# Loading 256 tokens: each of two transfers fills 64 partitions with whole 16 KB rows, instead of 128 partitions with 8 KB of each row

**Profiler page.** The page is one execution under the profiler, slowest core; times in us unless marked ns, Lnnn a source line. Parts: engine busy times, 40 slices in busy tenths (PEclk is TensorE's granted clock), DMA queues, the critical chain, the costliest instruction groups (busy, mean ns, idle before and its releaser), DMA issues.

```text
span 712.1 us, 8796 instructions; the slowest of 8 cores (698.4 to 712.1 us)
## 1 busy us (share of the span) xinstructions
PE 598.7 (84%) x3012; PEld 410.7 (58%) x3012; DVE 591.1 (83%) x880; ACT 452.0 (63%) x629; POOL 121.3 (17%) x95
## 2 busy tenths in 40 slices
PE   2799899999888989999888998998759789892555
PEld 1667688778656756679764455443336774392320
DVE  3899798898998999889769888888789898689800
ACT  2777977686868888978778777787646841041000
POOL 1000000010010000000010000000074584488610
PEclk9999999999999999999879888999979658787697
DMA  8999999999999999999999999999999999899992
GB/s 256 338 312 341 344 338 343 328 340 344 340 341 327 322 345 343 344 331 338 339 336 348 328 338 341 341 344 331 335 336 344 342 315 334 291 331 338 340 319 110
DMA packets 34220, 233.10 MB, mean 327 GB/s; under 512 B 5650, under 2 KB 5666, under 8 KB 5866
## 3 DMA queue, kind: packets, MB, share of 16 engines
q1 hardware_dynamic: 24048, 174.34, 72.4%
q0 software_dynamic: 9968, 58.13, 24.3%
q10 hardware_dynamic: 160, 0.07, 0.1%
HBM read 245.97 MB, written 0.26 MB: 346 GB/s over the span
## 4 chain that ended last, share of the span: by engine, by line
PE 37%; DMA 25%; DVE 24%; issue 6%; ACT 6%; DVEq 0%; POOLq 0%; SPq 0%; POOL 0%; ACTq 0%
DMA raw<-in_units 14%; DVE wlo L1371 10%; PE PS L880 6%; DMA raw<-in_expert_u,eidx 5%; PE PS L881 5%; PE PS L890 4%; DMA gx<-in_expert_v,vidx 4%; PE PS L891 4%; ACT whi L536 3%; PE PS L935 3%; PE PS L1294 2%; PE PS L875 2%; DVE raw L1731 2%; PE PS L877 2%; PE PS L876 2%
## 5 line engine op out<-in xcount | busy, mean ns | idle before, releaser
L1371 DVE TENSOR_TENSOR wlo<-raw,whi 128x1024 fp32r<-128x1024 f32 x328 | 389.7, 1234 | 38.6 <-ACT whi L536 18.5
L536 ACT ACTIVATE whi<-raw 128x1024 fp32r<-128x1024 f32 x328 | 333.8, 1053 | 100.4 <-DMA raw<-in_units 30.5
L880 PE MATMUL PS<-whi,xt 128*128 128x512 f32 x288 | 122.2, 424 | 10.8 <-DVE wlo L1371 10.4
L881 PE MATMUL PS<-wlo,xt 128*128 128x512 f32 x288 | 115.9, 403 | 0.0
L880 PEld LDWEIGHTS PS<-whi,xt 128*128 128x128 f32 x288 | 55.6, 193 | 31.3 <-DVE wlo L1371 13.9
L881 PEld LDWEIGHTS PS<-wlo,xt 128*128 128x128 f32 x288 | 55.7, 193 | 9.3
L890 PE MATMUL PS<-whi,heads_t 128*64 128x512 f32 x128 | 58.7, 458 | 2.8 <-DVE wlo L1371 2.7
L891 PE MATMUL PS<-wlo,heads_t 128*64 128x512 f32 x128 | 54.9, 429 | 0.0
L935 PE MATMUL PS<-const,ev 64*128 64x32 f32 (+2 forms) x272 | 36.8, 279 | 14.6 <-ACT ev L631 10.6
L935 PEld LDWEIGHTS PS<-const,ev 128*128 128x128 f32 (+1 forms) x272 | 35.0, 196 | 24.1 <-ACT ev L631 14.1
L1731 DVE SCALAR_TENSOR_TENSOR raw<-raw,xw 128x2048 f32<-128x2048 f32 x16 | 36.3, 2286 | 6.5 <-DMA raw<-in_expert_u,eidx 6.4
(11 more groups left out here) (386 smaller groups left out, 932.8 us busy)
## 6 DMA issues: line engine op xcount, KB each, us to landing
raw<-in_units SPq DMA_DIRECT2D x164, 1024.0 KB, 12.5
xs<-in_x_seq SPq DMA_DIRECT2D x2, 1024.0 KB, 9.2
raw<-in_expert_u,eidx POOLq DMA_INDIRECT x17, 21.3
x<-in_x_own POOLq DMA_DIRECT2D x1, 256.0 KB, 8.1
out<-ev SPq DMA_DIRECT2D x1, 256.0 KB, 2.1
raw<-in_expert_v,vidx POOLq DMA_INDIRECT x14, 14.7
gx<-in_expert_u,eidx POOLq DMA_INDIRECT x9, 16.5
gx<-in_expert_v,vidx POOLq DMA_INDIRECT x9, 24.1
```

What stands on the lines that cost most here:

```text
L536: act.activation(whi[:, u % HI, :], raw[:, n % RAW, (u % 2) * HW:(u % 2 + 1) * HW], ACT.Copy).then_inc(hi_made, 1)
L880: pe.matmul(PS[:, b % 2, :], x, vh, start=first, stop=False)
L881: mm = pe.matmul(PS[:, b % 2, :], x, vl, start=False, stop=last)
L1371: dve.tensor_tensor(wlo[:, u % LO, :], raw[:, n % RAW, (u % 2) * HW:(u % 2 + 1) * HW], whi[:, u % HI, :].bitcast(F32), ALU.subtract).then_ ...
```

**Starting point.**

| | us |
|---|---|
| median of 3 runs | 714.34 |
| the three runs | 714.34, 714.47, 711.97 |
| span of the profiled execution, slowest core | 712.1 |
| spans of the 8 cores | 698.4 to 712.1 |
| TensorE busy | 598.7 (84%) |
| VectorE busy | 591.1 (83%) |
| ScalarE busy | 452.0 (63%) |
| GpSimd busy | 121.3 (17%) |
| loads `xs<-in_x_seq`, 2 of 1024 KB, issue to landing | 9.2 (median) |
| loads `raw<-in_units`, 164 of 1024 KB, issue to landing | 12.5 (median) |

**Computes.**

```python
def hybrid_layer(x, ...):                       # x (1, 256, 2048)
    xn = rms_norm(x, norm1_w)                   # over the 2048 columns of each token
    proj = xn @ w_in
    (q_m, k_m, v_m, o_m, i_m, f_m, q_a, k_a, v_a, g_m, g_a) = jnp.split(proj, cuts, axis=-1)
    ...                                         # hm: mLSTM branch; ha: window attention branch
    y = jax.nn.sigmoid(g_m) * (hm @ w_proj_m) + jax.nn.sigmoid(g_a) * (ha @ w_proj_a)
    x = x + y @ w_out
    x = x + peer(rms_norm(x, norm2_w), w_peer_q, sub_keys, expert_u, expert_v)
    return x
```

**Patch.** Before, transfer n brings columns n of the tile, 8 KB of every partition's 16 KB. Now transfer n brings partitions 64n to 64n + 63, with both of their tokens, which lie next to each other in memory. Bytes, layout and the number of transfers are the same. Since each token half is now complete only when both transfers have landed, ScalarE and VectorE each wait for both.

```diff
         @block.sync
         def _(sp):
             for n in range(2):
-                sp.dma_start(xs[:, n, :], x_seq[:, n, :]).then_inc(x_in[n], 16)
+                at = slice(n * P // 2, (n + 1) * P // 2)
+                sp.dma_start(xs[at], x_seq[at]).then_inc(x_in[n], 16)
             for n in range(B_END * UPB):
                 if n >= RAW:
                     sp.wait_ge(lo_made, 2 * (n - RAW + 1))
...
             act.activation(sd[:, 0:1], eps_t[:], ACT.Sqrt)
-            act.wait_ge(x_in[0], 16)
+            for n in range(2):
+                act.wait_ge(x_in[n], 16)
             act.activation(kt[:].rearrange("p h s -> p (h s)"), xs[:, 0, :], ACT.Square, accum_out=ss[:, 0:1]
                            ).then_inc(n_sq, 1)
...
-            dve.wait_ge(x_in[1], 16)
+            for n in range(2):
+                dve.wait_ge(x_in[n], 16)
             dve.scalar_tensor_tensor(PS[:, 4:8, :].rearrange("p b c -> p (b c)"), xs[:, 1, :], 1.0, xs[:, 1, :], ALU.mult,
                                      ALU.mult, accum_out=ss[:, 1:2]).then_inc(n_sq, 1)
```

**Outcome.** The edit hardly moved the run time (+0.36%).

| | before | after |
|---|---|---|
| median of 10 runs, us | 714.16 | 716.04 |
| lowest to highest, us | 711.3 to 722.37 | 713.75 to 718.87 |
| ratio, 95% interval | | 1.0036 [1.002, 1.0052] |
| profiled execution, us; its slowest core's span | | 718.87; 717.1 |
| tokens, issue to landing, median us (slowest core) | 9.2 | 11.0 |

The kernel became 0.36% slower: 0.0036 x 714.16 = 2.6 us, 1.4 to 3.7 by the interval. Now and then a die runs at a lower granted clock and the execution takes longer: all ratios leave such executions out, so this one is a little above that of the two medians (1.0026), and of the trace with VectorE's square done twice, which has such a die, only the first 50 us are read. One span says little here: those of the profiled executions are 5 us apart.

A forecast was written before the change was run, and what follows sets the result against it. The prediction took the start (both token transfers must land) and the always busy DMA stream as bounds; 714.3 + 2 us on the stream, the overlapping landing not added, gave 716.3 us, range 712.0 to 720.0 us.

The forecast's parts named there:

- half the partitions are slower: Opening: token transfers filling half the partitions run at some 220 GB/s, so 9.5 us, 2 us more on the stream.
- the moved square of ScalarE: Start: ScalarE's square waits for the later landing; its 1.91 + 0.19 us hide under VectorE's 2.30 + 0.14 us, costing nothing.
- The landing: Start: both token transfers land 1 to 2 us later, overlapping the stream's 2 us and not added to it.
- The path to the end: Stream, 16 to 500 us: transfer time lost ahead of the busy DMA engines is mostly passed on, 2 us.
- the sum: Whole kernel: 714.3 us plus 2 us on the stream gives 716.3 us.
- The slower rival: Tokens at half of 338 GB/s need 12.4 us, 4.9 us more, all passed on: 719.2 us; chance 0.25 with neighbours.

**Why the prediction was right, and which of its steps missed.**

The main cause of the 2.6 us: the tokens land later, VectorE begins its work that much later, and it does not catch up: it is busy 31.1 of the 34 us from 16 to 50 us, and from 50 us on the transfers, by then behind, set the pace. The tokens land later because a transfer into partitions 0 to 63 or 64 to 127 alone moves its bytes more slowly than one that fills both ends: the two token transfers took 11.3 instead of 9.0 us from first to last packet. VectorE's square of the tokens started at 14.99 instead of 12.19 us (mean of eight cores, 2.8 us later), its sixteenth low half of a weight unit was done at 54.3 instead of 51.3 us, and the kernel ended 2.6 us later.

- **That half the partitions are slower was right, and nearly right in size.** The prediction put all bytes of the opening at some 220 instead of 280 GB/s. The 220 was an estimate for which it named no row, so the closeness is partly luck. While the tokens were under way the core moved 204 instead of 263 GB/s, the tokens alone 186 instead of 233. The median packet took 1.26 us for 16 KB instead of 0.31 us for 8 KB, the mean one 1.22 instead of 0.46 us. With each transfer filling every second partition, all else kept, the mean was 0.88 us for 16 KB and the kernel took 0.9997 [0.9965, 1.003] of the time before. With rows of 8 KB and a cut at partition 64, the mean was 0.59 us for 8 KB and VectorE's square was 2.2 us late. So it is the span of partitions, not the length of the rows.
- **That the moved square of ScalarE costs nothing was right.** It ends at 17.32 us, VectorE's at 17.69 us. The version with every second partition has the same waits and showed no loss.
- **The landing was mis-sized.** It was put at 1 to 2 us later, and the square that waits for it came 2.8 us later. The prediction took 280 GB/s, the mean of 2 to 16 us, for the rate of the tokens, and so 7.5 us for their transfers. They took 9.0 us, at 233 GB/s, as the stretch holds other loads and faster weights too. With the change they took 2.3 us more, and their first packet started 0.3 us later (2.35 instead of 2.03 us).
- **The path to the end was the wrong one.** The prediction passed 2 us on as transfer time lost on a stream that is always busy, and took the landing to be hidden under it. But the stream won half of its loss back: 0.84 MB were missing by 14 us, and from 14 to 20 us the changed kernel moved 404 GB/s against 336, which left 0.43 MB, 1.3 us. Doing VectorE's square twice, with no transfer touched, started the computation 2.3 us later and cost 1.0028 [0.9998, 1.0058], 2.0 us; loading a weight unit first made the tokens 3.4 us late at full rate and cost 1.0053 [1.0027, 1.0079], 3.8 us. With the change and the second square together it was 4.6 us in all (1.0064 [1.0029, 1.0099]). A late start is thus not absorbed by the seven buffers. They fill, VectorE is saturated (15.00 of 15 us busy from 35 to 50 us on core 1 of the changed kernel) and frees them late, and the DMA queue runs dry: a share of 0.92 there against 1.00 before, 0.93 against 0.97 as the mean of eight cores. The stretch from 35 to 50 us on core 1 with the change, then before it:

```profile
35.00:50.00 15.00, 12.88 (x69) 9.78 (x68) 15.00 (x24) 12.25 (x17) 0.00 (x0) 1.00 0.92 309
```

```profile
35.00:50.00 15.00, 13.80 (x71) 10.42 (x72) 14.79 (x26) 11.78 (x15) 0.00 (x0) 1.00 1.00 345
```

  The columns are the busy us of TensorE, its weight loads, VectorE, ScalarE and GpSimd, then the granted clock, the DMA share and GB/s. VectorE is nearly as busy before, but it had begun earlier and the buffers came free in time.

- **Why the sum still came out.** In part by luck: the 2 us were worked out as lost transfer time, and the late start, which set the end, happened to be of much the same size, as the slow transfers cause both. Both show in the bytes moved by 50 us, from where the transfers set the pace (share 1.00 in both kernels from 50 to 500 us). The change moved 0.89 MB less by then, 2.6 us at 338 GB/s; 0.43 MB of it was missing at 20 us, the rest went between 20 and 50 us. By 60 us it was 1.07 MB, 3.2 us, so the close match at 50 us should not be taken for exact.
- **The slower rival** (half of 338 GB/s, 12.4 us for the tokens, 4.9 us more) did not come. Its 12.4 us are not far from the 11.3 us measured; but the transfers had taken 9.0 us before, not the 7.5 us that it started from, so only 2.3 us were added.

What stays open: how the 2.6 us would split if one of the two routes were closed; why many token packets were slow before the change too (0.46 us on average, 0.31 by the median); and why the weights moved at 404 GB/s for 6 us after the late landing. Lost transfer time alone costs too (an additional 1 MB behind the tokens, which landed on time, took 2.1 us, 1.0029 [1.0004, 1.0054]), by a late weight unit 0, for which ScalarE waited 3.3 to 4.9 us. In the changed kernel no engine waited for that unit on any core, so the late tokens are the wait that ends last there.

**What to carry to other kernels.**

Cut a load along its columns, or by every second partition, not at partition 64: two half-tile transfers, one to each end and queued one behind the other, took 11.3 us here for what took 9.0 us. Compare transfers by their whole length or by the mean packet; the median packet made this loss look like a factor of two. In a kernel whose stream is always busy, look at how many buffers' time lies between the first landing and the first free buffer; if the consumer is saturated then, expect most of its late start at the end, whatever the stream's average says (2.3 us cost 2.0 us, -0.1 to 4.2, and 3.4 us cost 3.8 us, 1.9 to 5.7). A useful measure for such openings is the bytes moved by the time at which the transfers take over the pace.

**What the runs showed that was not expected.**

- The DMA busy share hides this loss. It read 0.96 in 2 to 16 us on the slowest core with the change, 0.95 before, while the rate fell from 280 to 225 GB/s: slow packets count as busy.
- 64 partitions are not slow as such: every second partition gave 285 GB/s in that stretch (mean of eight cores), as 128 partitions did (287).
- Seven buffers of 1 MB, some 3.1 us each, did not absorb a start that was 3.4 us late (3.8 us, 1.9 to 5.7); for one that was 2.3 us late the time alone leaves it open (2.0 us, -0.1 to 4.2), but the bytes went missing there too (0.75 MB by 50 us).
- A slow opening is followed by a fast stretch: 404 GB/s from 14 to 20 us with the change, 336 before (mean of eight cores). The other two kernels whose transfers fill one end of the tile at a time had 408 and 403 there, the rest 335 to 343. Bytes missing at one moment are no measure of what the end will cost.
